# Second layer's last eight modulation pages multiplied in the first layer's attention and routing, their biases and scale added in one tile later

**Profile.** The page is one execution under the profiler, slowest core; times in us unless marked ns, Lnnn a source line. Parts: engine busy times, 40 slices in busy tenths (PEclk is TensorE's granted clock), DMA queues, the critical chain, the costliest instruction groups (busy, mean ns, idle before and its releaser), DMA issues.

```text
span 1784.5 us, 19903 instructions
## 1 busy us (share of the span) xinstructions
PE 1550.3 (87%) x6788; PEld 715.9 (40%) x6788; DVE 616.7 (35%) x1194; ACT 249.2 (14%) x497; POOL 247.2 (14%) x376
## 2 busy tenths in 40 slices
PE   4999897789999999888884799999899999898881
PEld 2445444545433333333332344545433333333330
DVE  2499645743622222122123320233622222212224
ACT  2110023621100000000002111011100000000001
POOL 0024020000112111111110001000121121121110
PEclk9899998999999999999997899999999999999996
DMA  9754233041699999999997654252899999999995
GB/s 345 262 175 174 97 140 154 25 154 45 233 415 418 419 419 420 420 420 420 421 418 288 222 196 142 95 236 75 310 418 420 417 418 419 420 420 420 419 421 225
DMA packets 118640, 534.15 MB, mean 299 GB/s; under 512 B 18185, under 2 KB 19010, under 8 KB 68138
## 3 DMA queue, kind: packets, MB, share of 16 engines
q1 hardware_dynamic: 96016, 493.46, 68.9%
q0 software_dynamic: 12032, 21.08, 3.2%
q10 hardware_dynamic: 10522, 18.64, 3.0%
HBM read 522.55 MB, written 27.33 MB: 308 GB/s over the span
## 4 chain that ended last, share of the span: by engine, by line
PE 38%; SPq 19%; DMA 15%; DVE 4%; issue 3%; ACT 2%; ACTq 0%; POOLq 0%; DVEq 0%
SPq L497 18%; PE psum_pair_B L1775 12%; DMA scratch<-w_up 8%; PE psum_pair_C L1797 7%; PE psum_pair_B L1666 4%; PE psum_pair_A L1666 4%; DMA weight_ring<-w_up 3%; PE psum_pair_C L1713 3%; PE psum_pair_D L1713 3%; DMA scratch<-modulation_rows 1%; DMA weight_ring<-w_ada 1%; PE psum_pair_C L1607 1%; PE psum_pair_D L1784 1%; PE psum_pair_D L1706 1%; DVE scratch L1351 1%
## 5 line engine op out<-in xcount | busy, mean ns | idle before, releaser
L1775 PE MATMUL psum_pair_B<-weight_ring,gates_by_token 128*64 128x512 f32 x1408 | 313.5, 594 | 25.4 <-DMA weight_ring<-w_up 21.8
L1775 PE MATMUL psum_pair_B<-scratch,gates_by_token 128*64 128x512 f32 x896 | 199.3, 593 | 11.4 <-DMA scratch<-w_up 11.4
L1351 DVE TENSOR_TENSOR scratch<-psum_pair_B,scratch 128x256 f32<-128x256 f32 x72 | 30.6, 424 | 507.5 <-ACT scratch L884 507.5
L1775 PEld LDWEIGHTS psum_pair_B<-weight_ring,gates_by_token 128*64 128x64 f32 x1408 | 112.5, 137 | 218.8 <-issue 194.2
L1797 PE MATMUL psum_pair_C<-weight_ring,scratch 128*64 128x512 f32 x704 | 160.8, 597 | 25.0 <-issue 22.6
L692 POOL DMA_INDIRECT expert_rows<-scratch,scatter_rows x72 | 73.4, 1019 | 717.7 <-DVE scratch L1363 717.7
L1666 PE MATMUL psum_pair_A<-scratch,weight_ring 128*128 128x128 f32 (+1 forms) x512 | 146.4, 444 | 4.4 <-DVE scratch L1402 2.8
L884 ACT ACTIVATE scratch<-psum_pair_B 128x256 f32<-128x256 f32 x72 | 27.6, 383 | 841.9 <-PE psum_pair_B L1775 841.9
L1666 PE MATMUL psum_pair_B<-scratch,weight_ring 128*128 128x128 f32 (+1 forms) x512 | 142.2, 436 | 0.0
L1775 PEld LDWEIGHTS psum_pair_B<-scratch,gates_by_token 128*64 128x64 f32 x896 | 74.7, 137 | 131.5 <-issue 120.2
L1445 DVE SCALAR_TENSOR_TENSOR weight_ring<-weight_ring,params 128x655 f32<-128x655 f32 x120 | 117.1, 976 | 5.0 <-DVE gates_by_token L1093 0.9
(11 more groups left out here) (357 smaller groups left out, 1478.2 us busy)
## 6 DMA issues: line engine op xcount, KB each, us to landing
weight_ring<-w_gate SPq DMA_DIRECT2D x88, 1024.0 KB, 27.2
weight_ring<-w_up SPq DMA_DIRECT2D x88, 1024.0 KB, 28.2
weight_ring<-w_down SPq DMA_DIRECT2D x88, 1024.0 KB, 28.1
weight_ring<-w_ada SPq DMA_DIRECT2D x24, 2048.0 KB, 8.7
scratch<-w_up SPq DMA_DIRECT2D x40, 1024.0 KB, 27.9
scratch<-w_down SPq DMA_DIRECT2D x40, 1024.0 KB, 27.6
scratch<-w_gate SPq DMA_DIRECT2D x40, 1024.0 KB, 26.6
weight_ring<-w_in_e SPq DMA_DIRECT2D x5, 2048.0 KB, 14.5
```

Of the source, the lines that this page charges most:

```text
L1351: tt(HID[par], PB[B_][:, 512 * par + 256:512 * par + 512], SIL[par], ALU.mult).then_inc(sig("hidden", l), 1)
L1775: ins = mm(PB[B_][CAP * q:CAP * (q + 1), 512 * par:512 * par + 512].rearrange("p (u n) -> p u n", u=2), XGT[par][:, at:at + CAP], w[:, :, ...
```

**Starting point.**

| What | us |
|---|---|
| median of three runs (1784.57 to 1785.18) | 1784.78 |
| the profiled execution's own time | 1786.67 |
| its span | 1784.5 |
| TensorE busy in the span | 1550.3 (87%) |
| VectorE busy | 616.7 (35%) |
| ScalarE busy | 249.2 (14%) |
| GpSimd busy | 247.2 (14%) |
| data moved | 534.15 MB, mean 299 GB/s |

**Computes.**

```python
for i in range(DEPTH):
    mod = (cond @ p['w_ada'][i] + p['b_ada'][i])[:, None, :]
    sh1, sc1, g1, sh2, sc2, g2 = jnp.split(mod, 6, axis=-1)
    h = rmsnorm(x, p['g_norm1'][i]) * (1 + sc1) + sh1
    m = even_mixer(h, ...) if i % 2 == 0 else odd_mixer(h, p, j)   # attention | pooling and short convolution
    x = x + g1 * m
    h = rmsnorm(x, p['g_norm2'][i]) * (1 + sc2) + sh2
    y = hmoe(h, ...)                                                # 32 experts, two for each token
    x = x + g2 * y
```

**Modification.** Pages 4 to 8 of the second layer are multiplied in the first layer's attention, one over four units, through the free second half of one PSUM pair. Pages 9 to 11 are multiplied in routing, in place of eleven of fifteen identity products. They use the ring's buffers 1 and 4 and scratch's 7 and 8, so three pages of the first experts are loaded there after them. The bias is not added per page: ScalarE copies the products out, TensorE sums the row groups, ScalarE copies the row, GpSimd stores it raw. After the first layer's experts GpSimd reads all rows back into one tile, adds all biases in one instruction, adds one and multiplies the gain for the scale, and stores the finished rows. The eight bias rows' loads of before and the work in the second mixer are gone.

```diff
@@ -270,14 +270,19 @@
                   (0, mix("in_e", 0)), (1, mix("in_e", 1)), (2, ada(0, 4)), (3, ada(0, 5)), (2, ada(0, 6)), (3, ada(0, 7)),
                   (2, ada(0, 8)), (3, ada(0, 9)), (2, ada(0, 10)), (3, ada(0, 11)), (2, mix("in_e", 2)), (3, mix("in_e", 3)),
                   (0, mix("in_e", 4)), (1, ada(1, 0)), (1, ada(1, 1)), (1, ada(1, 2)), (1, ada(1, 3)),
-                  (2, mix("out_e", 0)), (3, mix("out_e", 1))],
-                 [(0, mix("in_o", 0)), (1, mix("in_o", 1)), (2, mix("in_o", 3)), (3, ada(1, 4)), (3, ada(1, 5)),
-                  (3, ada(1, 6)), (3, ada(1, 7)), (0, mix("in_o", 2)), (3, ada(1, 8)), (3, ada(1, 9)), (3, ada(1, 10)),
-                  (3, ada(1, 11)), (3, mix("out_o", 0)), (1, mix("out_o", 1))]]
+                  (2, mix("out_e", 0)), (3, mix("out_e", 1)),
+                  (1, ada(1, 4)), (1, ada(1, 5)), (1, ada(1, 6)), (1, ada(1, 7)), (1, ada(1, 8)),
+                  (4, ada(1, 9)), (7, ada(1, 10)), (8, ada(1, 11))],
+                 [(0, mix("in_o", 0)), (1, mix("in_o", 1)), (2, mix("in_o", 3)), (3, mix("out_o", 0)), (0, mix("in_o", 2)),
+                  (1, mix("out_o", 1))]]
+        LATE = [("ada", 1, c) for c in range(4, 12)]
+        IN_ATTENTION = 5
+        LATE_ORDER = [(what, m) for m in range(IN_ATTENTION) for what in ("products", "pick")]
+        LATE_ORDER += [("products", 5), ("products", 6), ("pick", 5), ("products", 7), ("pick", 6), ("pick", 7)]
+        LATE_COUNT = {step: n + 1 for n, step in enumerate(LATE_ORDER)}
 
         ADA_ORDER = [(0, c) for c in (0, 2, 1, 3, 4, 5, 6, 7, 8, 9, 10, 11)] + [(1, c) for c in range(12)]
         ADA_NO = {name: n for n, name in enumerate(ADA_ORDER)}
-        ODD_STEPS = [("xc", j) for j in range(HC)] + [("hd", 0), ("cg", 0), ("hd", 1), ("cg", 1), ("hd", 2)]
 
         def bias_at(n):
...
@@ -417,7 +414,24 @@
             ins.then_inc(psum_taken[uses[name][0]], 1)
             return ins
 
+        def late_bank(m):
+            return bank(D_, 1) if m < IN_ATTENTION else bank(B_, (m - IN_ATTENTION) % 2)
+
+        def late_rows_at(m):
+            at = 2048 if m < IN_ATTENTION else 1024
+            return GW[:, at + 512 * (m % 2):at + 512 * (m % 2) + 512]
+
+        def late_row_at(m):
+            room = free45 if m < IN_ATTENTION else GW
+            return room[0:2, 512 * (m % 2):512 * (m % 2) + 512]
+
+        def rows_all(l):
+            return 16 * 4 + 16 * 3 * l
+
         def page_free(eng, name):
+            if name in LATE:
+                eng.wait_ge(sig("late_ready"), LATE_COUNT[("products", LATE.index(name))])
+                return
             p, n = uses[last_product.get(name, name)]
...
@@ -511,17 +523,29 @@
                     return SEQ_OF[pos] + 1 + (pos in TWICE_AT)
 
                 owners = moe_base[l][1]
+
+                def late_page(m):
+                    _, name, src, s, before = next(p for p in plan if p[1] == LATE[m])
+                    if before is not None:
+                        page_free(sp, before)
+                    sp.dma_start(slot(s).rearrange("p (k n) -> p k n", k=DC), src).then_inc(slot_full[s], 16)
+
                 if l == 0:
+                    late_page(0)
                     page_free(sp, owners[0])
                     load(0, 0, 0)
+                    for m in range(1, IN_ATTENTION):
+                        late_page(m)
                     page_free(sp, owners[1])
                     load(0, 0, 1)
                     sp.wait_ge(sig("cat_u"), HC)
-                    load(1, 1, 1)
+                    for i in range(2):
+                        sp.wait_ge(sig("raw_stored", i), 16 * ((IN_ATTENTION + 1 - i) // 2))
+                    late_page(5)
                     page_free(sp, ("av", NU - 1))
                     sp.wait_ge(sig("outputs_stored"), 32)
-                    load(2, 2, 1)
-                    load(2, 2, 2)
+                    late_page(6)
+                    late_page(7)
                     page_free(sp, owners[2])
                     load(0, 0, 2)
                     page_free(sp, owners[3])
@@ -542,6 +566,10 @@
                     load(1, 1, 1)
                 page_free(sp, ("lg", l, NT - 1))
                 load(1, 1, 2)
+                if l == 0:
+                    for m, st, kind in ((5, 1, 1), (6, 2, 1), (7, 2, 2)):
+                        page_free(sp, LATE[m])
+                        load(st, st, kind)
                 page_free(sp, ("weights", l))
                 load(2, 2, 0)
...
@@ -637,6 +665,35 @@
             pool.sem_inc(sig("squares_summed"), 1)
             for n in range(2, 2 * HC):
                 cosines(n)
+            def late_out(m):
+                pool.wait_ge(sig("late_taken"), LATE_COUNT[("pick", m)])
+                c = 4 + m
+                pool.dma_start(mod_dram[1, :, c * 512:(c + 1) * 512], late_row_at(m)).then_inc(sig("raw_stored", m % 2), 16)
+
+            def late_finished():
+
+                both, both_bias = GW[0:16, 2048:2560], GW[0:16, 2560:3072]
+                scale, scale_bias, gain = GW[0:4, 3072:3584], GW[0:4, 3584:4096], GW[0:4, 0:512]
+                for i in range(2):
+                    pool.wait_ge(sig("raw_stored", i), 16 * 4)
+                for c in range(2):
+                    raw = mod_dram[1, c].rearrange("(r n) -> r n", n=512)
+                    bias = a["b_ada"][1].rearrange("(r n) -> r n", n=512)
+                    for dst, src in ((both[8 * c:8 * c + 8], raw[4:12]), (both_bias[8 * c:8 * c + 8], bias[4:12]),
+                                     (scale[2 * c:2 * c + 2], raw[8:10]), (scale_bias[2 * c:2 * c + 2], bias[8:10]),
+                                     (gain[2 * c:2 * c + 2], a["g_norm2"][1].rearrange("(r n) -> r n", n=512))):
+                        pool.dma_start(dst, src).then_inc(sig("raw_back"), 16)
+                pool.wait_ge(sig("raw_back"), 16 * 10)
+                pool.tensor_tensor(both, both, both_bias, ALU.add)
+                link(pool.tensor_tensor(scale, scale, scale_bias, ALU.add))
+                link(pool.tensor_scalar(scale, scale, 1.0, None, ALU.add))
+                link(pool.tensor_tensor(scale, scale, gain, ALU.mult))
+                for c in range(2):
+                    rows = mod_dram[1, c].rearrange("(r n) -> r n", n=512)
+                    pool.dma_start(rows[4:8], both[8 * c:8 * c + 4]).then_inc(sig("rows_stored", c), 16)
+                    pool.dma_start(rows[10:12], both[8 * c + 6:8 * c + 8]).then_inc(sig("rows_stored", c), 16)
+                    pool.dma_start(rows[8:10], scale[2 * c:2 * c + 2]).then_inc(sig("rows_stored", c), 16)
+
             def scaled_router(l):
 
...
@@ -651,21 +710,26 @@
 
             for l in range(2):
                 if l == 0:
+                    late_out(0)
                     scaled_router(0)
+                    late_out(5)
+                    late_out(6)
                 if l == 1:
 
                     pool.wait_ge(sig("combined", 0), NT)
-                    pool.memset(GW[:, 3072:4096], 0.0).then_inc(sig("starts_zero"), 1)
                     for at in (0, 8 + NS, 16 + TOK):
                         pool.memset(XP[:, at:at + 8], 0.0)
                     for at in (0, 1 + NS, 2 + TOK):
                         ins = pool.memset(TP[:, :, at:at + 1], 0.0)
                     ins.then_inc(sig("pads_zero"), 1)
-                    for c in range(4, 12):
-                        rows_out(1, c)
+                    late_finished()
                     scaled_router(1)
                 pool.wait_ge(sig("block_of_pair"), 2 * (l + 1))
                 pool.tensor_tensor(VAL[:, 1], EQ, rows_flat[1].unsqueeze(2).broadcast_to([128, 10, NBLK]), ALU.mult).then_inc(sig("row_values"), 1)
+                if l == 0:
+                    late_out(7)
+                    for i in range(2):
+                        pool.wait_ge(sig("raw_stored", i), 16 * 4)
                 after(pool, "table", l)
                 pool.wait_ge(sig("h2_stored", 0), 48 * (l + 1))
...
@@ -837,10 +901,20 @@
             def modulation_columns(l):
 
                 for i in range(2):
-                    act.wait_ge(sig("rows_stored", i), 16 * 4 * (l + 1))
+                    act.wait_ge(sig("rows_stored", i), rows_all(l))
                 for q in range(2):
                     for c in range(2):
                         act.dma_start(MT[:, q, c], mod_dram[l, c, (4 - q) * D:(5 - q) * D].rearrange("(p k) -> p k", k=DC)).then_inc(sig("tables_loaded"), 16)
+
+            def late_rows(m):
+                act.wait_ge(sig("late_ready"), LATE_COUNT[("products", m)])
+                act.activation(late_rows_at(m), late_bank(m), ACT.Copy).then_inc(sig("late_taken"), 1)
+
+            def late_row(m):
+                act.wait_ge(sig("late_ready"), LATE_COUNT[("pick", m)])
+                if m >= 2:
+                    act.wait_ge(sig("raw_stored", m % 2), 16 * (m // 2))
+                act.activation(late_row_at(m), late_bank(m)[0:2], ACT.Copy).then_inc(sig("late_taken"), 1)
 
```

(101 more changed lines are left out.)

**Estimate beforehand.** The prediction took TensorE to set the pace in the second layer's mixer. Its terms summed as 1784.8 - 29 (mixer) + 5 (attention) + 1 (routing) = 1762 us, 8 times in 10 between 1753 and 1771.

**Outcome.** Run time went down by 1.5%.

The changed kernel took 1759.7 us (median of four runs, 1752.78 to 1762.07) against 1784.67 us (four runs, 1782.33 to 1785.18): a ratio of 0.9854, 95% interval 0.9832 to 0.9875, 25 us faster. The forecast was 1762 us.

What follows compares the result with a forecast made beforehand.

Steps and rivals of the forecast that it cites:

- The main cause: Second layer's mixer: TensorE sets the pace in a 159.9 us chain, of which the eight pages account for about 33 us.
- The mixer: Second layer's mixer: taking out the eight pages' TensorE work and most of the page wait gains 29 us.
- a wait that would stay at the first pooling map: Second layer's mixer: part of the 8.01 us page wait stays before the first pooling map, estimated at 4 us.
- Attention: First layer's attention: five moved pages add 14 us of TensorE work, charged as 5 us slower.
- ScalarE's ten copies: First layer's attention: ScalarE gets ten more copies while TensorE takes its work in order; part of the 5 us charge.
- Routing: First layer's routing: three pages go where TensorE multiplied only to stay busy; the cost may be 1 us.
- the three moved expert pages: First layer's routing: their loads, about 15 us at 420 GB/s, fit in before the first expert gives up a buffer.
- the store that GpSimd must await before its first gather: First layer's routing: GpSimd must see a store landed before its first gather, which may cost 1 us.
- The bias tile: Adding of biases on GpSimd, with its transfers, has over 100 us before its rows are read.

**Why the prediction was nearly right in the sum and off in its terms.**

**The main cause, as forecast.** The second mixer is a chain of TensorE's work. Taking eight pages' products and row sums out of it, with a wait for the first page's load, took the mixer from 179.5 to 145.3 us, 34 us, while the whole kernel gained 25 us by the medians (1784.67 to 1759.7), 30 us in a second measurement (1786.01 to 1755.76). With the pages simply left out of the kernel before (its second layer then read the first layer's rows), that stretch took 146.8 us and the kernel 1752.1 us. With the loads alone left out and all the work kept (on a page already there), the stretch took 171.0 us: about 8.5 us were the load's, with the half-clock products behind its wait, and about 25 us TensorE's own.

**The mixer was undersized: 29 us forecast, 33 to 34 measured.** The forecast gave 33 us for the pages and took 4 us off for a wait that would stay at the first pooling map. That wait was some 1.5 us. Another 1.5 us came from the first projection's first part, 7.11 us in both profiles of the changed kernel where it had been 8.62. It was no gift of the pages' absence: with the pages left out of the kernel before it took 8.54 us, at a granted clock of 0.93 from 986 to 1010 us as before, where the changed kernel had 1.00. About 1 us is not placed.

**Attention: 5 us slower forecast, 3 us faster measured.** This step failed in its sign. The forecast read that TensorE had room (66 of 90 us busy) but feared its fixed order and ScalarE's ten copies. The pace of a unit (one token tile and head), 4.41 us, is set by the round through VectorE and ScalarE, since the next scores wait for the exponentials of the last. TensorE stood still 1.12 us before each unit's scores; the added work of a unit, about 0.9 us, fits in that gap, and the pace stayed at 4.41 us. What was left out of the sum is the clock. In the kernel before it was 0.64 of full speed from 280 to 290 us, 0.68 from 290 to 300 and 0.73 from 360 to 370, so partly at 1.2 GHz. TensorE was busy 4.55 of the 10 us up to 290, and 6.80 of the 10 us up to 360. With the pages' work there it was busy 6.20 and 7.51 us in the same windows, and the clock was 1.00, 2.4 GHz, from 290 to 300 and from 360 to 370 us. Fifteen useless identity products in the kernel before did the same: attention went from 100.4 to 96.3 us, all of it in its first four units and from the sixteenth on, where the clock had been low, and the kernel from 1786.01 to 1780.95 us. The Trainium skill, "TensorE: Matmul & The Clock Gate", section "What's actually happening", says that the throttled state is the default and that activity releases it. The trace agrees: from 290 to 300 us the clock was 0.68 without added work and 1.00 with either kind of it.

**Routing: 1 us forecast, 7 us measured.** This step was mis-sized. The forecast expected the three moved expert pages to fit in before the first expert gives up a buffer, and saw the store that GpSimd must await before its first gather, but priced it at 1 us. The pages did fit in. The chain shows the store's landing, 5.00 us, then a first gather that took 7.55 us, then a first expert whose first products took 9.11 us instead of 7.10, at half clock after TensorE had stood still from 480 to 484 us (busy 0.61 of 4 us). The gathered rows were turned 6.4 us later than before, counted from the last router tile. Of this, 1.4 us is the table of the rows to gather, written 22.1 us after that tile where it was 20.7. With the rows in a place where the gathers need not wait for them, the 6.4 us fell to 2.1, the 7.10 us were back, and routing with the experts took 530.3 us, against 538.1 and 537.3 in two profiles of the changed kernel and 530.9 before; the whole kernel took 1752.21 us against 1755.76, with runs that overlap. So the buffer shared by the last rows and the first gathers is the cause of the 7 us. Only 1.6 us of it is the gather's earlier issue; that it also landed 2.8 us sooner is measured and not explained. The size of the cost fits with transfers that wait for the late first expert: with the pages in and no buffer given up, they moved 24 and 0 GB/s in the 8 us from 484 us on (406 and 192 with the rows elsewhere), and the experts behind take 419 GB/s, so a pause is not made up. The mistake was to compare when two things are ready and to forget that in full transfer traffic both landings are slow, that an idle TensorE then starts slow, and that the transfers stand still meanwhile. The three raw stores of routing took 5.0 to 5.6 us to land, in traffic of 421 to 427 GB/s, the five of attention 1.6 to 4.9. The Trainium skill, "DMA: Bandwidth & Descriptors", section "Anatomy of one DMA — SWDGE (gpsimd) path", puts the fixed cost of such a transfer at about 2 us, mostly the receipt of the write; by its fit a 4 KB store would take 2.0 us, an estimate. Of the eight here one, at 1.6 us, was below it, and the three in full traffic took over twice as long; the measured times decide.

**The bias tile, as forecast, costs nothing.** GpSimd had issued the stores of the finished rows by 1009.3 us, and ScalarE reads them back at 1134.7 us.

**How it came out.** The terms measured in the trace are -34, -3 and +7, where -29, +5 and +1 were forecast. The errors cancel in part, 5 and 8 us one way and 6 the other, which leaves a sum of -30 for -23; the medians gave -25 and -30. The range of 1753 to 1771 us held both medians. That the first, 1759.7 us, lies 2 us from the forecast is partly luck: one of the three terms had the wrong sign, one was a seventh of its size, and the kernel's runs differ by 9 us.

**What to carry to other kernels.**

Moving TensorE's work from a stretch where it is the chain to one where it waits pays in full only if the receiving stretch's rhythm is set elsewhere: compare the added work of one round with the idle time before that round's first product, not with the mean busy share. Filling such gaps can pay twice, since the clock may stay up; fifteen useless products made the kernel before 5 us faster. And see which buffer a moved piece leaves behind: here small rows in the buffer of the first gathers cost routing 7 us, more than anything else in the move (3.5 us of the whole kernel by the medians). When the stretch behind is bound by transfers, watch for the time in which they have no free buffer to fill.

**What the runs showed of the hardware that was not expected.**

- Work that does nothing made the kernel faster by 5 us (1786.01 to 1780.95), with the granted clock at 1.00 where it had been 0.68 and 0.73; the unit's pace of 4.41 us did not change, and attention has 4.1 us of the gain.
- With the rows elsewhere the first gather landed in 4.79 us where that of the changed kernel took 7.55, in traffic of 328 and 369 GB/s while each was under way. This stays open.
- Runs of one kernel differ by up to 9 us (1752.78 to 1762.07). Two places of it were seen: the way to the first scores, 277.8 to 282.8 us, and the second output projection, 83.6 or 87.9 us, the latter with the granted clock at 1.00 or 0.93.
